# The start of a two-layer kernel: x in pieces between weight chunks, turns alternating with them

**Trace summary.** The page is one execution under the profiler, slowest core; times in us unless marked ns, Lnnn a source line. Parts: engine busy times, 40 slices in busy tenths (PEclk is TensorE's granted clock), DMA queues, the critical chain, the costliest instruction groups (busy, mean ns, idle before and its releaser), DMA issues.

```text
span 2451.8 us, 29803 instructions
## 1 busy us (share of the span) xinstructions
PE 2431.2 (99%) x11143; PEld 2016.1 (82%) x11143; DVE 1319.7 (54%) x1478; ACT 1181.0 (48%) x1488; POOL 55.8 (2%) x96
## 2 busy tenths in 40 slices
PE   8999999999999999999999999999999999999998
PEld 7788888888888888888888888888888888888886
DVE  4675455666666655445454454565545445454443
ACT  5544455555555544445455544544444444444443
POOL 0000000000000000001120000000000000000000
PEclk9999999999999999999999999999999999999999
DMA  6565455555555555556655555555665666655653
GB/s 229 171 189 164 146 182 188 186 183 187 186 184 184 188 185 188 189 189 186 185 170 172 159 161 186 185 185 184 188 190 187 190 192 187 190 189 205 191 192 142
DMA packets 240899, 449.38 MB, mean 183 GB/s; under 512 B 20027, under 2 KB 26747, under 8 KB 240683
## 3 DMA queue, kind: packets, MB, share of 16 engines
q1 hardware_dynamic: 239904, 445.94, 57.4%
q0 software_dynamic: 544, 2.06, 0.3%
q10 hardware_dynamic: 363, 0.18, 0.0%
HBM read 446.02 MB, written 2.10 MB: 183 GB/s over the span
## 4 chain that ended last, share of the span: by engine, by line
PE 69%; issue 29%; DVE 0%; DMA 0%; ACT 0%; SPq 0%; POOLq 0%; POOL 0%; DVEq 0%; ACTq 0%
PE acc L533 22%; PE acc L535 22%; PE acc L534 21%; PE bank L524 2%; PE bank L665 1%; PE bank L693 0%; PE bank L723 0%; PE bank L642 0%; DMA x_res<-in_x 0%; PE bank L694 0%; PE bank L668 0%; DVE xT_lo L1321 0%; DVE w_lo L1206 0%; PE bank L708 0%; PE acc L545 0%
## 5 line engine op out<-in xcount | busy, mean ns | idle before, releaser
L1206 DVE TENSOR_TENSOR w_lo<-w_raw,w_hi 128x1024 fp32r<-128x1024 f32 (+1 forms) x844 | 1031.2, 1222 | 1084.5 <-ACT w_hi L894 1082.7
L894 ACT ACTIVATE w_hi<-w_raw 128x1024 fp32r<-128x1024 f32 (+1 forms) x844 | 891.1, 1056 | 1222.7 <-PE acc L535 1220.0
L533 PE MATMUL acc<-w_hi,xT_hi 128*128 128x512 f32 (+1 forms) x2240 | 881.1, 393 | 1.2 <-DVE w_lo L1206 1.2
L535 PE MATMUL acc<-w_hi,xT_lo 128*128 128x512 f32 (+1 forms) x2240 | 871.1, 389 | 0.0
L534 PE MATMUL acc<-w_lo,xT_hi 128*128 128x512 f32 (+1 forms) x2240 | 870.2, 388 | 0.0
L535 PEld LDWEIGHTS acc<-w_hi,xT_lo 128*128 128x128 f32 x2240 | 421.0, 188 | 87.6
L533 PEld LDWEIGHTS acc<-w_hi,xT_hi 128*128 128x128 f32 x2240 | 421.1, 188 | 87.3 <-issue 3.3
L534 PEld LDWEIGHTS acc<-w_lo,xT_hi 128*128 128x128 f32 x2240 | 421.4, 188 | 83.7
L533 PE MATMUL acc<-w_hi,f_hi 128*128 128x512 f32 x704 | 277.2, 394 | 0.0
L535 PE MATMUL acc<-w_hi,f_lo 128*128 128x512 f32 x704 | 276.1, 392 | 0.0
L534 PE MATMUL acc<-w_lo,f_hi 128*128 128x512 f32 x704 | 273.6, 389 | 0.0
(11 more groups left out here) (189 smaller groups left out, 1162.9 us busy)
## 6 DMA issues: line engine op xcount, KB each, us to landing
w_raw<-in_w_up SPq DMA_DIRECT2D x264, 512.0 KB, 3.4
w_raw<-in_w_in SPq DMA_DIRECT2D x200, 512.0 KB, 3.6
w_raw<-in_w_down SPq DMA_DIRECT2D x176, 512.0 KB, 3.7
w_raw<-in_w_gate SPq DMA_DIRECT2D x88, 512.0 KB, 3.5
w_raw<-in_w_out SPq DMA_DIRECT2D x64, 512.0 KB, 3.6
w_raw<-in_w_branch_a SPq DMA_DIRECT2D x16, 512.0 KB, 3.5
w_raw<-in_w_branch_b SPq DMA_DIRECT2D x16, 512.0 KB, 3.6
w_raw<-in_w_in SPq DMA_DIRECT2D x10, 320.0 KB, 3.1
```

The lines of the kernel that those rows point to most:

```text
L533: pe.matmul(o, l, w_hi[:, slot, k, 0:width], start=start, stop=False)
L535: last = pe.matmul(o, m, w_hi[:, slot, k, 0:width], start=False, stop=stop)
L894: act.activation(in_slot(w_hi, slot, width), in_slot(w_raw, slot, width), ACT.Copy).then_inc(w_split_hi, 1)
L1206: dve.tensor_tensor(in_slot(w_lo, slot, width), in_slot(w_raw, slot, width), in_slot(w_hi, slot, width).bitcast(F32), ALU.subtract).then_i ...
```

**Timings so far.**

| what | value |
|---|---|
| median of 3 runs | 2450.83 us |
| lowest, highest | 2450.44, 2454.04 us |
| span of the profiled execution | 2451.8 us |
| TensorE busy | 2431.2 us, 99% of the span |
| VectorE busy | 1319.7 us, 54% |
| ScalarE busy | 1181.0 us, 48% |
| DMA | 449.38 MB, mean 183 GB/s |
| first 1/40 of the span (61 us): TensorE busy | tenths: 8, all later slices 9 but the last |

**Computes.**

```python
def first_block(x, attn_norm_g, w_in, ...):
    h = rmsnorm(x, attn_norm_g)          # x: (1, 256, 2048)
    z = h @ w_in
    ...
    x = x + jnp.concatenate([y_pool, y_attn], axis=-1) @ w_out
    x = x + conv_ffn(rmsnorm(x, ffn_norm_g), w_up, conv_w, conv_b, w_down)
    return x

def reference(x, ...):
    x = first_block(x, ...)
    return second_block(x, ...)          # a second layer, and a final rmsnorm
```

**Modification.** The loads of x become five pieces (columns 0-256, 256-512, then three of 512). The first two go ahead of the first two weight chunks, the third ahead of the third, the last two ahead of the fifth. The first weight chunk is loaded and split in two halves with semaphores of their own, and its twelve matmuls are put in another order (`first_columns`). x is turned four tiles (256 columns) at a time, twice before the first weight product and then once after each of the first six chunks, and the splits of x and of weights alternate on ScalarE and VectorE. The identity and the gains are loaded from ScalarE's queue, the taps later from GpSimd's. TensorE multiplies a constant tile six times before it waits for its first input and three times after the first turn; the results are overwritten. Squares, `rstd0` and the turn of the taps come at later chunks. Context lines of the diff are cut to those beside an edit.

```diff
@@ -38,6 +38,7 @@
 KEYS = P + S
+X_PIECES = ((0, 256), (256, 512), (512, 1024), (1024, 1536), (1536, D))
@@ -109,10 +110,10 @@
-    for n in range(4):
-        put(n, "square0", n)
-    put(4, "rstd0")
-    put(5, "turn_taps"); put(6, "copy_taps")
+    for n, step in enumerate((1, 2, 3, 5)):
+        put(step, "square0", n)
+    put(6, "rstd0")
+    put(6, "turn_taps"); put(7, "copy_taps")
     for n in range(2):
@@ -306,13 +307,15 @@
         acc_taken = [sem("acc_taken0"), sem("acc_taken1")]
-        x_loaded = [sem(f"x_loaded{n}") for n in range(4)]
+        x_loaded = [sem(f"x_loaded{n}") for n in range(5)]
+        w_first_loaded, w_first_hi, w_first_lo = sem("w_first_loaded"), sem("w_first_hi"), sem("w_first_lo")
         const_loaded, ident_loaded, rows_loaded, taps_loaded, pool_loaded = (sem(n) for n in (
         gqk_ready, premultiplied, angles, tables = sem("gqk_ready"), sem("premultiplied"), sem("angles"), sem("tables")
+        warm_set = sem("warm_set")
         consts_set, squared, mean_ready, rstd_ready = sem("consts_set"), sem("squared"), sem("mean_ready"), sem("rstd_ready")
@@ -364,8 +367,16 @@
-                sp.dma_start(x[:, :, n * CW:(n + 1) * CW],
-                             a["x"][0].rearrange("(t p) d -> p t d", p=P)[:, :, n * CW:(n + 1) * CW]).then_inc(x_loaded[n], 16)
+                lo_, hi_ = X_PIECES[n]
+                sp.dma_start(x[:, :, lo_:hi_],
+                             a["x"][0].rearrange("(t p) d -> p t d", p=P)[:, :, lo_:hi_]).then_inc(x_loaded[n], 16)
+            def load_first(name, col):
+                v = weight_view(name, col, CW, 0)[0]
+                sp.dma_start(w_raw[:, 0, 0], v[:, 0]).then_inc(w_first_loaded, 16)
+                sp.dma_start(w_raw[:, 0, 1], v[:, 1]).then_inc(w_loaded[0], 16)
+                chunk.now += 1
@@ -389,8 +400,6 @@
-            sp.dma_start(ident[:], a["c_ident"]).then_inc(ident_loaded, 16)
-            sp.dma_start(rows[0:G_ROWS, 0:P], a["gains"]).then_inc(rows_loaded, 16)
             g = 0
@@ -402,9 +411,15 @@
                     for c in ks:
-                        if chunk.now < 4:
+                        if chunk.now < 3:
                             load_x(chunk.now)
-                        load(name, col, width, c)
+                        elif chunk.now == 4:
+                            load_x(3)
+                            load_x(4)
+                        if chunk.now == 0:
+                            load_first(name, col)
+                        else:
+                            load(name, col, width, c)
                         if name == "w_down_2" and col == 0 and c == 16:
@@ -424,6 +439,9 @@
+            pool.wait_ge(w_split_lo, 1)
+            pool.dma_start(rows[0:CT, P:5 * P].rearrange("p (k c) -> p k c", c=P),
+                           a["taps"].rearrange("k (r c) -> r k c", c=P)).then_inc(taps_loaded, 16)
             pool.wait_ge(w_split_lo, 8)
@@ -535,6 +553,23 @@
+            def first_columns():
+                for k in range(KC):
+                    pe.wait_ge(*((w_first_hi, 1) if k == 0 else (w_split_hi, 1)))
+                    if k == 0:
+                        pe.wait_ge(split_hi, 1)
+                    for t in range(NT):
+                        pe.matmul(acc[0][t][:], xT_hi[:, k, t * P:(t + 1) * P], w_hi[:, 0, k], start=k == 0, stop=False)
+                    if k == 0:
+                        pe.wait_ge(split_lo, 1)
+                    for t in range(NT):
+                        pe.matmul(acc[0][t][:], xT_lo[:, k, t * P:(t + 1) * P], w_hi[:, 0, k], start=False, stop=False)
+                    pe.wait_ge(*((w_first_lo, 1) if k == 0 else (w_split_lo, 1)))
+                    for t in range(NT):
+                        last = pe.matmul(acc[0][t][:], xT_hi[:, k, t * P:(t + 1) * P], w_lo[:, 0, k], start=False, stop=False)
+                return last
             def kw_columns(c, g):
@@ -568,10 +603,14 @@
                 for c, kc in enumerate(ks):
+                    starting = g == 0 and c == 0
                     if need and c in need:
                         pe.wait_ge(*need[c])
-                    pe.wait_ge(w_split_lo, chunk.value(1))
-                    for k in range(0 if kind == "kw" else KC):
+                    if starting:
+                        last = first_columns()
+                    else:
+                        pe.wait_ge(w_split_lo, chunk.value(1))
+                    for k in range(0 if kind == "kw" or starting else KC):
                         last = columns(c, k, width, stationary(kind, kc * KC + k),
@@ -777,22 +816,30 @@
+            def warm(count):
+                for _ in range(count):
+                    pe.matmul(acc[1][0][:], w_lo[:, RING - 1, 0, 0:P], w_lo[:, RING - 1, 0], start=True, stop=True)
+            pe.wait_ge(warm_set, 1)
+            warm(6)
             pe.wait_ge(rows_loaded, 16)
-            def turn_input(n):
-                pe.wait_ge(x_loaded[n], 16)
-                for m in (2 * n, 2 * n + 1):
-                    b = (m + 1) % 4
-                    wait_bank(b)
-                    four(b, lambda cc, t: x[:, t, (2 * m + cc) * P:(2 * m + cc + 1) * P], split_full, 1)
-                    splits.now += 1
-                    free[b] = (split_lo, splits.now)
+            def turn_input(m):
+                piece = m if m < 2 else 1 + m // 2
+                pe.wait_ge(x_loaded[piece], 16)
+                b = (m + 1) % 4
+                wait_bank(b)
+                four(b, lambda cc, t: x[:, t, (2 * m + cc) * P:(2 * m + cc + 1) * P], split_full, 1)
+                splits.now += 1
+                free[b] = (split_lo, splits.now)
             turn_input(0)
+            warm(3)
             turn_input(1)
@@ -850,8 +897,8 @@
-                    need = {c: (split_lo, c + 1) for c in range(8)}
-                    steps = {0: lambda: turn_input(2), 1: lambda: turn_input(3)}
+                    need = {c: (split_lo, c + 1) for c in range(1, 8)}
+                    steps = {c: lambda m=c + 2: turn_input(m) for c in range(6)}
                 elif name == "w_out" and col == 0:
@@ -1076,15 +1123,26 @@
-            act.dma_start(rows[0:CT, P:5 * P].rearrange("p (k c) -> p k c", c=P),
-                          a["taps"].rearrange("k (r c) -> r k c", c=P)).then_inc(taps_loaded, 16)
+            def input_high(m):
+                high([xT_hi[:, 2 * m], xT_hi[:, 2 * m + 1]], (m + 1) % 4, G_ATTN1 + 2 * m)
+            act.dma_start(ident[:], a["c_ident"]).then_inc(ident_loaded, 16)
+            act.dma_start(rows[0:G_ROWS, 0:P], a["gains"]).then_inc(rows_loaded, 16)
             act.wait_ge(cols_turned, 1)
             act.wait_ge(cols_ready, 1)
-            for m in range(KT // 2):
-                high([xT_hi[:, 2 * m], xT_hi[:, 2 * m + 1]], (m + 1) % 4, G_ATTN1 + 2 * m)
-                if m % 2:
-                    split("w_in", groups[0][2])
+            input_high(0)
+            act.wait_ge(w_first_loaded, 16)
+            act.activation(w_hi[:, 0, 0], w_raw[:, 0, 0], ACT.Copy).then_inc(w_first_hi, 1)
+            loads[0].now += 1
+            act.wait_ge(w_loaded[0], loads[0].sixteens())
+            act.activation(w_hi[:, 0, 1], w_raw[:, 0, 1], ACT.Copy).then_inc(w_split_hi, 1)
+            chunk.now += 1
+            input_high(1)
+            split("w_in", CW)
+            for m in (2, 3):
+                split("w_in", CW)
+                input_high(m)
@@ -1170,6 +1228,8 @@
                         split(name, width)
+                        if g == 0:
+                            input_high(c)
                     if chunk.now - 1 - LEAD >= 0:
@@ -1426,12 +1486,23 @@
+            def input_low(m):
+                low([xT_lo[:, 2 * m], xT_lo[:, 2 * m + 1]], [xT_hi[:, 2 * m], xT_hi[:, 2 * m + 1]], (m + 1) % 4, G_ATTN1 + 2 * m)
+            dve.memset(w_lo[:, RING - 1, 0].bitcast(F32), 1.0).then_inc(warm_set, 1)
             dve.memset(minus_half[:], -0.5).then_inc(consts_set, 1)
             dve.wait_ge(cols_ready, 1)
-            for m in range(KT // 2):
-                low([xT_lo[:, 2 * m], xT_lo[:, 2 * m + 1]], [xT_hi[:, 2 * m], xT_hi[:, 2 * m + 1]], (m + 1) % 4, G_ATTN1 + 2 * m)
-                if m % 2:
-                    split(groups[0][2])
+            input_low(0)
+            dve.wait_ge(w_first_hi, 1)
+            dve.tensor_tensor(w_lo[:, 0, 0], w_raw[:, 0, 0], w_hi[:, 0, 0].bitcast(F32), ALU.subtract).then_inc(w_first_lo, 1)
+            chunk.now += 1
+            dve.wait_ge(w_split_hi, chunk.value())
+            dve.tensor_tensor(w_lo[:, 0, 1], w_raw[:, 0, 1], w_hi[:, 0, 1].bitcast(F32), ALU.subtract).then_inc(w_split_lo, 1)
+            input_low(1)
+            split(CW)
+            for m in (2, 3):
+                split(CW)
+                input_low(m)
             dve.tensor_tensor(gqk[:], cols[:, G_Q:G_Q + 1], cols[:, G_K:G_K + 1], ALU.mult).then_inc(gqk_ready, 1)
@@ -1520,6 +1591,8 @@
                         split(width)
+                        if g == 0:
```

(1 more changed line is left out.)

**Outcome.** About level: a run takes 0.17% less time than it did.

The changed kernel takes 2447.13 us (median of 19 runs, 2446.46 to 2450.05) against 2451.48 us before (19 runs, 2450.1 to 2454.04) measured beside it: 4.35 us less, a ratio of 0.9983 with a 95% interval of 0.9977 to 0.9989.

A forecast was written before the change was run, and what follows sets the result against it. TensorE was taken to bound the whole kernel. Product at 8.7, chunks 22.8, turns 3.0, waits 0.5 and slow pace 1.0 gave 36.0 us, 4.8 earlier, 5.1 with less waiting: 2445.7 us, range 2443.2 to 2448.6.

The forecast's parts named there:

- the second piece: Start of the kernel: the second piece of x lands near 7.8 us, is turned, and the first product follows at 8.7.
- the slow first chunk: First weight chunk: its slow pace cost 2.4 us before; with constant matmuls but gaps between loads, 1.0 us is charged.
- Turns of four tiles: Between chunks of the first group: six turns of four tiles at about 0.5 us each, 3.0 us together.
- Waits in the group: First group of products: small waits of TensorE, 0.5 us in all.
- The sum for the end of the first group: End of the first group: product start, eight chunks, turns, waits and slow pace come to 36.0 us, 4.8 us earlier.
- 40.8 for the kernel before: End of the first group before the change: about 26.52 plus five chunks of 2.85, 40.8 us.
- somewhat less waiting: First group: with somewhat less waiting the gain is 5.1 us instead of 4.8.
- The rival outcome: First group: second piece at 10.5, full 2.4 us slow pace, about 4 us waits; group ends near 42, kernel 2452.

**Why the prediction was right, and which of its terms were not.**

The prediction was faster, 2445.7 us with a range of 2443.2 to 2448.6. The kernel took 2447.13 us, 4.35 us less than the 2451.48 measured beside it, where 5.1 less had been forecast.

**Main cause.** The whole gain is made before the first group of products is done, in the main because the useful work starts earlier. TensorE, which bounds this kernel for all of its length, starts its first product of weights earlier: at 9.18 instead of 13.02 us in one pair of profiles, at 8.49 instead of 11.69 in a second. The first group ends 3.97 and 2.98 us earlier in those pairs, and from that end to the end of the kernel it is 2411.1 to 2411.2 us in every one of nine traces, with and without the change. Nothing is won or lost later. In the second pair the profile of the kernel before is 1.6 us shorter than its median, so that pair shows less than the 4.35 to 4.94 us of the medians. About 1.6 us of the 4.35, by medians, hangs on the matmuls of the constant, whose removal left the first product about where it was (8.63 us) but raised the median; the other 2.8 remain without them.

**What makes the start earlier.** Before, from the landing of the first 512 columns of x, eight turns, four splits on ScalarE, the rounding of a whole chunk and its remainder on VectorE stood ahead of the first product: 5.19 us in both profiles. The new order with the old loads (and the constant matmuls) has 2.90 us there, and put the product 2.1 us ahead of where the old order had it with x landing at nearly the same time (9.58 against 11.69). With the new loads the first piece is turned and split and the first half of the weights rounded before the second piece of x arrives (in the first profile all by 8.2 us), and the product follows 0.41 to 0.77 us behind that piece. So the landing of the second piece, at 7.86 to 8.42 in three profiles, is the limit now. Which part of the new order gives most (turns in fours, the half chunk, or the order of its matmuls) was not separated. The prediction had this step right: it named the second piece, put it at 7.8 and the product at 8.7; measured were 8.42 and 9.18, then 8.08 and 8.49.

**How much each part is worth.** With the old loads under the new order the gain was 2.62 us instead of 4.35 to 4.94; without the constant matmuls it was 2.79. In the old kernel the new queues alone gained 0.90 us and the constants alone 1.01, and both intervals include no gain. By medians the parts do more together than alone, but the intervals of these runs reach about 2.5 us to either side, so the shares are estimates by medians. The new order without new loads and without constants was not run.

**The term that was mis-sized: the slow first chunk.** The prediction charged 1.0 us for it, of the 2.4 before. The profile of the changed kernel shows 5.16 us for the chunk where the next takes 2.84, a charge of 2.3; a second profile of the same kernel shows 2.85, no charge. The moment at which TensorE's pace doubles is not the same from execution to execution: in the profiles of the kernel before it came at the end of the first chunk once and midway through it the other time. Without any constant matmuls the median is 1.5 us above that of a kernel with thirteen of them on the same chip (2448.88 against 2447.37), which fits constants that make an early rise more frequent. The intervals of the two overlap, but seven of the ten runs without constants took longer than the slowest of the ten with thirteen. How often the rise comes early was not counted: each kernel has one or two profiles. The Trainium skill, TensorE: Matmul & The Clock Gate, Part 1, "What's actually happening", says that the lower clock is the default, that activity releases it, and that the moment varies by about 500 ns. These traces agree that the moment varies, 5.16 and 2.85 us for the same twelve matmuls, but not on how much: it came after 13.6 us in one profile and before 8.1 in the other, both with idle stretches in the early work. Here the measurement decides.

**Smaller terms.** Turns of four tiles were put at 0.5 us and took 0.35, 0.9 us less over six. Waits in the group were put at 0.5 and were none in the first profile and 1.4 us in the second, where the quick first chunk outran first the splits and then a load: ScalarE waited 3.03 us for a weight chunk. Of the 2.31 us by which the first chunk was quicker there, 0.9 remained. The sum for the end of the first group was 36.0 us, against 36.63 and 35.04. It came close by luck in part. In the first profile the product came 0.5 us later than forecast and the slow chunk cost 1.3 more, while turns and waits cost 1.2 less.

**Where the size was luck.** The 36.0 was set against 40.8 for the kernel before, whose profile was of a long execution. By the times, a median execution starts its second group at about 38.5 us before and 34.1 after (the medians less 2413.0 us, which is the same within 0.1 us in every trace; an estimate). So both ends were put about 2 us too late, and only their difference, 4.8 against 4.35, came out. Taken as it stands, the 36.0 would give 36.0 + 2413.0 = 2449.0 us, above the range. The 0.3 us added for somewhat less waiting rested on no row.

**The chances.** The gain was put slightly more likely above 0.2% than within it (0.53 against 0.44). It is 0.17%, with an interval of 0.11 to 0.23%: the less likely side by its median. The forecast was taken off the median of the first three runs, 2450.83; nineteen runs give 2451.48. The rival outcome, in which shared loads hold the second piece until 10.5 us and alternation adds 4 us of waits, did not occur: the second piece never landed after 8.42, and the waits were 0 and 1.4 us.

**What to carry to other kernels.**

In a kernel whose bounding engine hardly waits again once started, every microsecond of its start reaches the end one for one, and no more: measure the start as the time from the landing that is awaited to the first useful instruction, and cut what stands between. Load and prepare only what the first instruction needs, in pieces, and then see which landing binds; beyond that a quicker start runs in part into the splits and loads behind it (1.4 us of 2.31 were given back here). When a change is worth a few microseconds, one trace of each kernel is a sample: place the profiled execution within the timed runs, and take a second profile before explaining a stretch whose pace varies.

**What the runs showed of the hardware.**

- The pace of TensorE's first work varies from execution to execution of one file: twelve matmuls of 512 columns in 5.16 or 2.85 us (changed kernel), 5.26 or 4.05 us (kernel before). The times of 19 runs spread over 3.6 and 3.9 us.
- TensorE can fall back as well: in the old kernel with constants added, eight turns took 1.10 us at 7.21, the granted clock went from 1.00 to 0.50 during the idle stretch of 1.85 us that followed, and the same work at 10.16 took 1.97 us. That is from the upper of its two levels (2.4 GHz) to the lower (1.2 GHz). In the other traces, and in this one before the fall, the column reads 1.00 although the first matmuls of 512 columns start every 0.43 us, as at the lower level; there the durations tell the pace and the column does not.
- The same load of x, at the same place in the queue, landed at 7.83, 7.21 and 6.50 us in three executions of the old order.
